# The gate of a time-mix layer moved into the levels of its recurrence's first chunk, four chunks' scale and bias on GpSimd, and the recurrence's end in another order

**Profiler page.** One profiled execution on the slowest core, in us unless ns is written; L12 is line 12 of the kernel. 1 busy time (PEld: TensorE's weight loads), 2 busy tenths in 40 slices (PEclk: granted clock), 3 DMA queues, 4 the chain that ended last, 5 costly groups with the idle time before them and its releaser, 6 DMA issues.

```text
span 1633.1 us, 35624 instructions
## 1 busy us (share of the span) xinstructions
PE 1520.6 (93%) x14631; PEld 1446.0 (89%) x14631; DVE 1100.8 (67%) x1628; ACT 829.8 (51%) x1436; POOL 326.0 (20%) x349
## 2 busy tenths in 40 slices
PE   7778999999999968997986999999999997899998
PEld 7775999999999967876766999999999996599998
DVE  6967677757766477875566766557665579777753
ACT  5558644555444447743444544444444544755542
POOL 0704211122111142443201111111111132021100
PEclk9989999999999979999997999999999999899999
DMA  7540455554555533330002555555555541255553
GB/s 247 175 154 2 143 194 182 180 199 157 176 170 189 171 99 121 118 116 3 4 4 91 168 178 171 183 166 177 172 171 191 166 142 53 67 187 186 181 187 123
DMA packets 67697, 235.33 MB, mean 144 GB/s; under 512 B 8272, under 2 KB 11472, under 8 KB 67536
## 3 DMA queue, kind: packets, MB, share of 16 engines
q1 hardware_dynamic: 66096, 231.31, 42.6%
q10 hardware_dynamic: 1440, 1.76, 0.5%
HBM read 230.94 MB, written 1.05 MB: 142 GB/s over the span
## 4 chain that ended last, share of the span: by engine, by line
PE 79%; DVE 12%; issue 5%; ACT 2%; POOL 2%; DMA 0%; DVEq 0%; POOLq 0%; ACTq 0%
PE ps L499 77%; DVE w_lo L1909 2%; PE ps L507 1%; DVE cacc L2035 1%; DVE rs L2439 1%; DVE xraw L2283 1%; PE ps L896 1%; POOL sR L2829 1%; POOL sq L2839 0%; DVE scr L2642 0%; DVE ZZ L2407 0%; ACT w_hi L1288 0%; DVE sR L2138 0%; DVE hn L2271 0%; DVE sR L2698 0%
## 5 line engine op out<-in xcount | busy, mean ns | idle before, releaser
L1909 DVE TENSOR_TENSOR w_lo<-w_raw,w_hi 128x1024 fp32r<-128x1024 f32 x434 | 603.1, 1394 | 79.2 <-ACT w_hi L1288 79.1
L1288 ACT ACTIVATE w_hi<-w_raw 128x1024 fp32r<-128x1024 f32 x434 | 455.8, 1051 | 184.6 <-PE ps L499 174.8
L499 PE MATMUL ps<-x_hi,w_hi 128*128 128x272 f32 (+1 forms) x1800 | 520.3, 289 | 11.8 <-DVE w_lo L1909 11.8
L499 PE MATMUL ps<-x_hi,w_lo 128*128 128x272 f32 (+1 forms) x1800 | 516.8, 287 | 0.0
L499 PE MATMUL ps<-x_lo,w_hi 128*128 128x272 f32 (+1 forms) x1800 | 515.5, 286 | 0.0
L499 PEld LDWEIGHTS ps<-x_hi,w_hi 128*128 128x128 f32 x1800 | 341.5, 190 | 16.4 <-DVE w_lo L1909 12.2
L499 PEld LDWEIGHTS ps<-x_hi,w_lo 128*128 128x128 f32 x1800 | 341.5, 190 | 0.0
L499 PEld LDWEIGHTS ps<-x_lo,w_hi 128*128 128x128 f32 x1800 | 341.1, 189 | 0.3
L499 PE MATMUL ps<-f_prod_hi,w_lo 128*128 128x272 f32 (+1 forms) x880 | 251.0, 285 | 0.0
L499 PE MATMUL ps<-f_prod_hi,w_hi 128*128 128x272 f32 (+1 forms) x880 | 250.7, 285 | 0.0
L499 PE MATMUL ps<-f_prod_lo,w_hi 128*128 128x272 f32 (+1 forms) x880 | 250.2, 284 | 0.0
(11 more groups left out here) (390 smaller groups left out, 2232.3 us busy)
## 6 DMA issues: line engine op xcount, KB each, us to landing
w_raw<-w_dram SPq DMA_DIRECT2D x434, 512.0 KB, 3.4
h<-x_dram SPq DMA_DIRECT2D x4, 256.0 KB, 5.4
out_dram<-h SPq DMA_DIRECT2D x1, 1024.0 KB, 4.7
cs<-consts_dram SPq DMA_DIRECT2D x1, 704.0 KB, 7.7
cs<-consts_dram ACTq DMA_DIRECT2D x1, 552.5 KB, 3.4
cs<-consts_dram SPq DMA_DIRECT2D x1, 436.0 KB, 9.8
cs<-consts_dram SPq DMA_DIRECT2D x1, 400.0 KB, 3.1
Xc<-kcT ACTq DMA_DIRECT2D x2, 128.0 KB, 5.8
```

The costliest lines, as they stand in the source:

```text
L499: return pe.matmul(o, lhsT, rhs, start=start, stop=stop)
L1288: act.activation(hi_at(n), raw_at(n), ACT.Copy).then_inc(s_hi, 1)
L1909: dve.tensor_tensor(lo_at(n), raw_at(n), hi_at(n).bitcast(F32), ALU.subtract).then_inc(s_lo, 1)
```

**Timings so far.**

- median of 3 runs: 1636.29 us (1634.76 to 1636.34)
- profiled execution: 1635.1 us, span 1633.1 us
- TensorE busy: 1520.6 us (93%)
- VectorE busy: 1100.8 us (67%)
- ScalarE busy: 829.8 us (51%)
- GpSimd busy: 326.0 us (20%)
- HBM traffic over the span: 142 GB/s

**Reference program.**

```python
g = jax.nn.sigmoid(xg @ g1) @ g2
y = wkv7_scan(rh, decay, kh, vh, -kk, kk * ah)      # per step: sa = S a; S = S w + sa b + v k; y = S r
mu = jnp.mean(yf, axis=-1, keepdims=True)           # over the 64 channels of a head
var = jnp.mean((yf - mu) ** 2, axis=-1, keepdims=True)
yn = (yf - mu) * lax.rsqrt(var + RWKV_LN_EPS) * lnx_g + lnx_b
bonus = jnp.sum(rh * kh * r_k, axis=-1, keepdims=True) * vh
return ((yn + bonus) * g) @ w_o
```

**Modification.**

- TensorE's gate columns become a function `gate(k)`. Column 0 stands behind `first(0)`, 1 behind `off_diagonal(0, 0)`, 2 ahead of `doubled(0, 2)`, 3 ahead of and 4 and 5 behind `off_diagonal(0, 3)`, 6 ahead of and 7 behind `off_diagonal(0, 4)`. ScalarE's copies of them stand likewise. The splitting of the weight chunks beyond the gate moves to the end of chunk 0 on ScalarE (behind `doubled(0, 4)`) and on VectorE (behind the last decays).
- VectorE's `first(c)` is only the mask multiply; the identity add is `with_identity(c)`, for chunk `c + 1` behind `doubled(c, 2)`. The decays stand as two ahead of `doubled(0, 3)`, three behind it and three behind `off_diagonal(0, 4)`.
- GpSimd does `gained` for chunks 0 and 1 and for 2 and 3, with a semaphore between its two operations, and the low part for chunks 0 and 1 (`s_ylp`). VectorE keeps the low part of chunks 2 and 3, now behind chunk 4, and all of chunk 4, with a semaphore of its own (`s_yfl`).
- At the end TensorE centres chunk 3 ahead of `from_state(4)` and does `updates(4)` behind `fill(4)`, ahead of `keep(4)`. ScalarE rounds chunks 0 and 1 ahead of copying `UU`. VectorE normalises half of chunk 2 ahead of `off_diagonal(4, 4)`, the other half behind `from_state(4)`.

```diff
 # TensorE
-            for k in range(KT):
+            def gate(k):
                 b = opened()
...
             first(0)
+            gate(0)
...
             for c in range(NW):
...
                     centred(c - 2)
+                if c == 0:
+                    gate(1)
                 doubled(c, 0)
...
+                if c == 0:
+                    gate(2)
                 doubled(c, 2)
...
+                if c == 0:
+                    gate(3)
                 off_diagonal(c, 3)
...
+                if c == 0:
+                    gate(4)
+                    gate(5)
                 doubled(c, 3)
                 if old:
                     result(c - 1)
+                if c == 0:
+                    gate(6)
                 off_diagonal(c, 4)
+                if c == 0:
+                    gate(7)
...
+            centred(NW - 2)
             from_state(NW - 1)
             fill(NW - 1)
-            centred(NW - 2)
+            updates(NW - 1)
             keep(NW - 1)
-            updates(NW - 1)
             varied(NW - 2)
...
+            pe.wait_ge(s_ylp, 2)
             for n in range(KT):
-                dense(("rwo", n), YP, T2, KT, ("rk_w_o_2", 0), n * P, P, halves=(s_yl, 4) if n == 0 else None)
+                dense(("rwo", n), YP, T2, KT, ("rk_w_o_2", 0), n * P, P, halves=(s_yl, 2) if n == 0 else None)
 # ScalarE
-            for k in range(KT):
-                ahead(("gb", k))
+            upper(last_chunk["gb", KT - 1])
+            def gate(k):
                 act.wait_ge(s_mm, done["gb", k])
...
                 doubled(c, 4)
+                if c == 0:
+                    ahead(("gb", KT - 1))
             centred(NW - 2)
+            gated(0, 0, W0[2])
             updates(NW - 1)
             varied(NW - 2)
-            gated(0, 0, W0[2])
 # VectorE
-            ahead(("gb", KT - 1))
+            lower(last_chunk["gb", KT - 1])
...
-                dve.wait_ge(s_vec, own.n)
-                dve.tensor_tensor(d, d, every(id2[:, 0:n]), ALU.add).then_inc(s_e, 1)
+                entered[c] = own.n
+
+            def with_identity(c):
+                d = EE[:, :, 0:WS[c]]
+                dve.wait_ge(s_vec, entered[c])
+                dve.tensor_tensor(d, d, every(id2[:, 0:WS[c]]), ALU.add).then_inc(s_e, 1)
...
-                if c == 0:
-                    for k in range(4):
-                        decayed(k, 1, s_fd)
                 doubled(c, 2)
+                if new:
+                    with_identity(c + 1)
                 off_diagonal(c, 3)
...
                 if c == 0:
-                    for k in range(4, KT):
+                    for k in range(2):
                         decayed(k, 1, s_fd)
                 doubled(c, 3)
+                if c == 0:
+                    for k in range(2, 5):
+                        decayed(k, 1, s_fd)
+                if not new:
+                    normalised(c - 2, (0,))
                 off_diagonal(c, 4)
+                if c == 0:
+                    for k in range(5, KT):
+                        decayed(k, 1, s_fd)
+                    ahead(("gb", KT - 1))
...
-                if c > 1:
+                if c > 1 and new:
                     normalised(c - 2)
+            from_state(NW - 1)
+            normalised(NW - 3, (1,))
+            normalised(NW - 2)
             dve.wait_ge(s_yg, KT)
             dve.wait_ge(s_yb, KT)
-            from_state(NW - 1)
-            for z in range(2):
-                gained(z, 0, W0[2])
-            for z in range(2):
-                gated_rest(0, z, 0, W0[2])
-            normalised(NW - 2)
-            for z in range(2):
-                gained(z, W0[2], W0[4])
+            normalised(NW - 1)
             for z in range(2):
                 gated_rest(1, z, W0[2], W0[4])
-            normalised(NW - 1)
             for z in range(2):
                 gated_rest(2, z, W0[4], T2)
 # GpSimd, behind the masks LT of the last chunk
+            def gained(j, t0, t1):
+                for z in range(2):
+                    y, ks = rT[:, 4 * z:4 * z + 4, t0:t1], slice(4 * z, 4 * z + 4)
+                    pool.wait_ge(s_yn, 4 * j + 3 + z)
+                    pool.tensor_tensor(y, y, aT[:, ks, t0:t1], ALU.mult).then_inc(s_gps, own.one())
+                    pool.wait_ge(s_gps, own.n)
+                    pool.tensor_tensor(y, y, vT[:, ks, t0:t1], ALU.add).then_inc(s_yf, 1)
+
+            pool.wait_ge(s_yg, KT)
+            pool.wait_ge(s_yb, KT)
+            gained(0, 0, W0[2])
+            for z in range(2):
+                ks = slice(4 * z, 4 * z + 4)
+                pool.wait_ge(s_yh, z + 1)
+                pool.tensor_tensor(v3(YP.lo[:, :], KT)[:, ks, 0:W0[2]], rT[:, ks, 0:W0[2]], v3(YP.hi[:, :], KT)[:, ks, 0:W0[2]].bitcast(F32),
+                                   ALU.subtract).then_inc(s_ylp, 1)
+            gained(1, W0[2], W0[4])
```

More of the change, by code:

```diff
@@ L439, in build @@
         s_e, s_lt, s_st, s_ss = (sem(n) for n in ("s_e", "s_lt", "s_st", "s_ss"))
-        s_gph, s_gpl, s_ysq, s_yg, s_yb, s_yn, s_yf, s_yh, s_yl = (
-            sem(n) for n in ("s_gph", "s_gpl", "s_ysq", "s_yg", "s_yb", "s_yn", "s_yf", "s_yh", "s_yl"))
+        s_gph, s_gpl, s_ysq, s_yg, s_yb, s_yn, s_yf, s_yfl, s_yh, s_yl, s_ylp = (
+            sem(n) for n in ("s_gph", "s_gpl", "s_ysq", "s_yg", "s_yb", "s_yn", "s_yf", "s_yfl", "s_yh", "s_yl", "s_ylp"))
         s_rope = sem("s_rope")
@@ L1723, in gated @@
                     ks = slice(4 * z, 4 * z + 4)
-                    act.wait_ge(s_yf, 2 * j + z + 1)
+                    act.wait_ge(*((s_yf, 2 * j + z + 1) if j < 2 else (s_yfl, z + 1)))
                     act.activation(v3(YP.hi[:, :], KT)[:, ks, t0:t1], rT[:, ks, t0:t1], ACT.Copy).then_inc(s_yh, 1)
@@ L2381, in gram @@
                 dve.wait_ge(s_mm, done[name, c])
+                if name == "br" and c == 2:
+                    dve.wait_ge(s_mm, done["gb", KT - 1])
                 if name == "kr" and c >= 2:
@@ L2389, in gram @@
                                                           kept, ALU.mult))
+            entered = {}
             def first(c):
@@ L2430, in state, with normalised @@
                     dve.tensor_tensor(new, new, decay, ALU.mult).then_inc(s_ss, 1)
-            def normalised(c):
+            def normalised(c, halves=(0, 1)):
                 t0, n = W0[c], WS[c]
@@ L2436, in normalised @@
                 dve.wait_ge(*taken["yc", c])
-                for z in range(2):
+                for z in halves:
                     r, y = yrs[:, 4 * z * n:4 * (z + 1) * n], rT[:, 4 * z:4 * z + 4, t0:t0 + n]
@@ L2447, in gained @@
                 y, ks = rT[:, 4 * z:4 * z + 4, t0:t1], slice(4 * z, 4 * z + 4)
-                dve.wait_ge(s_yn, 2 * sum(w < t1 for w in W0) - (t1 == T2 and z == 0))
+                dve.wait_ge(s_yn, 2 * NW - 1 + z)
                 dve.tensor_tensor(y, y, aT[:, ks, t0:t1], ALU.mult).then_inc(s_vec, own.one())
                 dve.wait_ge(s_vec, own.n)
-                dve.tensor_tensor(y, y, vT[:, ks, t0:t1], ALU.add).then_inc(s_yf, 1)
+                dve.tensor_tensor(y, y, vT[:, ks, t0:t1], ALU.add).then_inc(s_yfl, 1)
             def gated_rest(j, z, t0, t1):
@@ L2474, in vector @@
             first(0)
+            with_identity(0)
             gram("kr", GK[0], 0)
```

3 lines of the change are left out of this document (added).

**Effect.** Faster: a run takes 0.61% less time than it did.

The changed kernel took 1629.80 us (median of 7 runs, 1624.80 to 1631.14). The kernel before took 1639.25 us on the same chip (median of 7, 1634.76 to 1642.76). The ratio is 0.9939 with a 95% interval of 0.9923 to 0.9955: 10.0 us less, between 7.4 and 12.6. The prediction was 1625.2 us in a range of 1620 to 1631 us, from a sum of -11.05 us. Of the 4.6 us between 1625.2 and 1629.8, 3.0 are the kernel before itself, whose median rose from 1636.29 to 1639.25 us with more runs, and 1.6 the sum (1639.25 - 1629.80 = 9.45 against 11.05).

What follows compares the result with a forecast made beforehand. The prediction took TensorE to bound the kernel (79% of the chain, VectorE 12%), with time won where it waits in the recurrence. Its terms, -6.65 - 2.45 + 1.15 - 0.65 - 2.45 = -11.05 us, took 1636.29 to 1625.2 us, range 1620 to 1631.

Steps and rivals of the forecast that it cites:

- Step 1: Ahead of chunk 0: the gate block leaves the way, so the first gram starts 6.65 us earlier (bounds 6.0 and 6.85).
- Step 2: Inside chunk 0: the new order shortens levels 2 to 4 while gate columns fill waits, -2.45 us (bounds 0 and -3.2).
- Step 3: Start of chunk 1: moved weight roundings delay the DT copy and ZZ, so TensorE goes on later, +1.15 us (0 to 2.1).
- slower rival: Chunks 1 to 3: the wait at chunk 1's start brings a lasting lower clock, costing 23 us: 1648 us, chance 0.03.
- Step 4: Chunk 1: without the identity add ahead of it, ZZ is free earlier, -0.65 us (bounds 0 and -0.9).
- Step 5: The tail: reordering and GpSimd taking scale and bias start the projection earlier, -2.45 us (bounds 0 and -4).
- Its five items: Tail: half normalising moved +0.2, chunk 3 normalised earlier -1.8, scale and bias -2.35, root of chunk 4 +0.75, meeting GpSimd +0.95 us.
- The unknown in it: Tail: a VectorE reciprocal beside GpSimd, taken at nothing; bounds nothing and 0.9 us each for two, 1.8 us.
- GpSimd did not become the tail: Tail rival: GpSimd collisions or late rounding on ScalarE hold up the end, the tail's gain is gone: 1627.7 us, chance 0.14.
- The columns did hide: Chunk 0 rival: gate columns do not hide, all 6.0 us lie on the way instead of 2.9: 1628.3 us, chance 0.08.
- The upper clock at the projection: Output projection rival: a shorter tail keeps the upper clock, saving the 3.0 us lost there: 1622.2 us, chance 0.08.
- The signs in the profile: Profile after: GpSimd's ten operations between 838 and 856 us, projection some 11 us earlier, again at a clock of about 0.5.

Runs made afterwards that it cites:

- only_order: Kernel before with only the new level order (identity add split off, decays spread), gate block and recurrence's end as before: 1633.87 us, ratio 0.9966.
- late_round: Changed kernel with the first three weight roundings moved off chunk 1's start, high parts behind doublings of chunks 2 and 3: 1623.50 us, ratio 0.9907.
- only_gate: Kernel before with only the gate's columns and three weight roundings moved; identity add, decays and recurrence's end as before: 1633.16 us, ratio 0.9963.
- order_no_pool: Changed kernel with scale, bias and gate of chunks 0 to 3 back on VectorE, new order of the end kept: 1630.32 us, ratio 0.9949.
- own_root: Changed kernel with the root of chunk 4 written to memory of its own: 1628.04 us, a single run.
- pool_rest: Changed kernel with GpSimd also forming the low part of chunks 2 and 3: 1628.84 us, a single run.
- busy_tail: Changed kernel with 56 useless 128 x 128 matmuls added on TensorE behind the last variance: 1627.93 us, a single run.
- late_root: Changed kernel with the edits of late_round and own_root together: 1624.56 us, ratio 0.9931.
- late_root_busy: Changed kernel with the edits of late_round, own_root and busy_tail, the last with 36 matmuls instead of 56: 1622.25 us, ratio 0.9903.

**Why the prediction was right, and where it was not.**

**Step 1** (-6.65): 6.92 us. The gram follows the last bonus matmuls without a pause, so it is just past the better bound (6.85), and the 0.2 us of issue gap was not there.

**Step 2** (-2.45): 2.06 us. The mechanism held: the one wait left in chunk 0 is 0.24 us long, and the clock stays up. The count "2.9 of 6.0 us of columns lie on the way" is borne out by only_order as nearly as it can be: 3.62 us without columns, plus the 1.4 us of lower clock that the columns spare, less 2.06 us, leaves 3.0 us.

**Step 3** (+1.15) is the term that was mis-sized: 2.68 us, outside its bounds of 0 to 2.1. The wait itself was right (1.04 us more). The other 1.64 us are the lower clock behind it. The prediction had that mechanism as its slower rival and priced it at three whole chunks, 23 us; what came was the small form, one stretch of less than 4 us, which it priced nowhere. In number it takes the place of the dip that ended chunk 0 before and that the changed kernel does not have there. late_round shows that both parts hang on the three roundings; only_gate shows that the wait alone is not enough. What else it takes is open. The 2.05 us wait was followed by the dip in all five traces that have it with the new order of chunk 0 (the changed kernel, order_no_pool, own_root, pool_rest and busy_tail), and not in the one with the old order.

**Step 4** (-0.65): 0.77 us, and 0.65 us alone in only_order.

**Step 5** (-2.45): 2.73 us, with errors that cancel. Its five items, as written, add up to -2.25 us and not to -2.45: a slip of 0.2 us in the prediction. Measured from the last transposes, normalising chunk 3 starts 2.23 us earlier (item and its +0.2: 1.6); scale and bias of two chunks are gone (2.33, predicted 2.35); the wait for the root is 1.28 us (0.75); GpSimd costs 0.78 us on the one multiplication of chunks 3 and 4 that it meets (0.95 for two); and the rounding of chunks 2 and 3, which the prediction took as moved at no gain, takes 1.25 us off ahead of chunk 4 and adds 1.05 us behind it. -2.23 - 2.33 + 1.28 + 0.78 - 0.20 = -2.70 us. One reading in it was loose: the mask multiply of 0.60 us, taken as one alone, ran beside GpSimd too and had begun 0.22 us ahead of GpSimd's operation. The price held all the same, for VectorE's operations on 432 elements take 0.61 us alone.

The unknown in it, a reciprocal beside GpSimd, was taken at nothing, and so it is: 1.49 us at 858.19 us, beside GpSimd's multiplication from 858.35 us on, 1.50 us at 862.16 us, beside its last addition, and 1.50 us at 864.83 us, when GpSimd has nothing left to do. The multiplications are held up: in all seven traces in which GpSimd does this work, each of VectorE's multiplications of 0.38 us in the recurrence's end that a GpSimd operation overlaps (26 in all, 0.67 to 1.17 us long) ends 0.24 to 0.25 us after that operation. The rule of the Trainium skill (SBUF — State Buffer, Who interferes with whom), that a VectorE instruction with at most one SBUF input, outside the modes that use two ports, does not contend with GpSimd, and that one with two SBUF inputs and a GpSimd instruction that reads SBUF exclude each other until the one that started first is done, agrees with these rows; the prediction had left out the condition on the modes.

**The rivals.** GpSimd did not become the tail: chunk 4's normalising ends last, and the cover on ScalarE held (it waits 0.92 us for the matmuls of UU behind the rounding of chunks 0 and 1). The columns did hide, as far as counted. The upper clock at the projection came in part: the slow stretch is shorter by 0.78 us, and busy_tail shows that what is left of it is worth 1.96 us. Together that is 2.74 us (27.18 - 24.44), so the price in the prediction, 3.0 us, was nearly right. Not shown is what shortened the stretch: it was not the shorter tail, for order_no_pool has a tail of 25.13 us and a projection of 26.02 us, own_root 22.54 and 26.90 us. No step of the sum had these 0.78 us; they made good half of the 1.42 us that follow.

**Not in the prediction:** 1.42 us in chunks 1 and 2, with two gaps of 0.40 and 0.60 us in which TensorE waits for nothing that the trace shows. They are no property of the change alone: over the same two steps own_root lost 1.11 us, busy_tail 0.89, late_root 0.55, pool_rest 0.28 and late_root_busy 0.27 us, though TensorE runs the same instructions there as in the changed kernel, in the same order, and only_order, without the columns, lost 0.84. order_no_pool, late_round, only_gate and the kernel before lost nothing.

The traces show where such gaps stand. There are 18 "issue" gaps over 0.2 us between the first gram and the projection in the eleven traces. Counted in TensorE's list of instructions, any two of them are a whole number of times 256 apart (to within one): 256 from `ps<-DT,ZZ` to `ps<-SS,kkr`, another 15 x 256 to `ps<-cs,ST` in chunk 4. The transfers that the profile calls "instruction" bring 16 KB each, here one about every 4 us, and each gap ends 1.2 to 1.5 us after one of them has landed (in the changed kernel they landed at 774.54 and 778.36 us, and TensorE went on at 775.73 and 779.72 us). At the same places without a gap it was 1.2 us or more as well, mostly 2 to 4 us. So TensorE seems to have waited there for its own instructions; that is argued from the traces, since no run was made for it.

**The signs in the profile** that the prediction named came as named but for three: GpSimd's ten operations run from 846.5 to 863.2 us, in the clock of before 841.5 to 858.3, not 838 to 856; the projection is 8.4 us earlier, not 11; and its first 6.6 us ran at 0.66, not at about 0.5.

**What to carry to other kernels.**

Two edits that both fill or remove the same idle time do not add up: price each with the other already in place, as the columns (6.14 us) and the order (3.54 us) gave 7.08 us together at the last transposes. When work is moved out of an engine's idle block, look where its by-products land, here three roundings of weights that cost 2.65 us at the start of the next chunk and nothing two chunks later. And where TensorE idles ahead of a long run of matmuls, useless ones that end just short of it can give back the slow start (1.96 us here), once one has counted their passes.

**What the hardware showed that was not expected.**

- The same wait of 2.05 us ahead of the same matmuls was followed by the lower clock in five traces and not in a sixth (only_gate), and two waits of 1.01 and 0.94 us with 0.6 us of matmuls between them were followed by it in only_order. Each of these dips cost 1.4 to 1.6 us and was over within 4 us. What else decides is open.
- After 8.20 us of filling matmuls an idle time of 0.72 us did not bring the clock down; after 8.7 us of idle in own_root the projection's first 23 matmuls came 0.227 us apart, with it 0.125 us.
- A VectorE multiplication of 0.38 us took 0.67 to 1.17 us beside GpSimd, and in all 26 cases ended 0.24 to 0.25 us after GpSimd's operation; a reciprocal of the same size on the same engine took 1.49 to 1.50 us with GpSimd and without.
- TensorE lost between 0 and 1.42 us in the same two steps of eight kernels that give it the same instructions there, in gaps that stand whole multiples of 256 instructions apart and end 1.2 to 1.5 us after a load of instructions has landed.
